# Weights packed on the host, one contiguous run for each partition of a load

### What does this kernel compute?

```python
def peer_ffn(h, w_q, sub_keys, u_tab, v_tab):
    ...
        q = (xc @ w_q).reshape(t, PEER_HEADS, 2, PEER_QDIM // 2)
        sc = jnp.einsum('thpc,hpnc->thpn', q, sub_keys).astype(jnp.float32)
        v_half, i_half = lax.top_k(sc, PEER_TOPK_HALF)
    ...
        top_s, pos = lax.top_k(cand, PEER_TOPK)
        expert = jnp.take_along_axis(cand_idx, pos, axis=-1)
        g = jax.nn.softmax(top_s, axis=-1)
        u = u_tab[expert]
        act = jax.nn.gelu(jnp.einsum('thkd,td->thk', u, xc).astype(jnp.float32), approximate=False)
        w = (g * act).astype(xc.dtype)
        return jnp.einsum('thk,thkd->td', w, v_tab[expert])
```

### What was edited?

Before, a load read its block out of the weight matrix as it stands: for every partition up to four separate runs of one row's 512 columns (2 KB; for `w_up` eight runs of 256 columns, in two DMAs). Now the host writes each weight matrix anew as a sequence of units, one for each load, in the order partition, row block, column; a load is then one DMA whose source is contiguous and gives each partition one run (8 KB for a unit of four blocks by 512 columns). Where a unit has fewer than 512 columns its blocks now lie side by side in the slot, and the matmul reads them there. The sub-keys, biases and gathers are as before, and so is the order of the loads.

```diff
+def packed(name, w):
+
+    parts = []
+    for (c0, k0), _ in UNITS[name].items():
+        n = dict(WEIGHTS[name][1])[c0]
+        block = w[:, 128 * k0:128 * k0 + 512, :]
+        cols = [block[:, :, c0:c0 + n]]
+        if name == "w_up":
+            cols.append(block[:, :, D_FF + c0:D_FF + c0 + n])
+        unit = np.concatenate(cols, 2)
+        unit = unit.reshape(len(w), -1, 128, unit.shape[2]).transpose(0, 2, 1, 3)
+        parts.append(unit.reshape(len(w), -1))
+    return np.concatenate(parts, 1)
...
             elif s[0] == "up" and (s[1], s[2]) != (0, 1):
-                loads += [(("up", s[1], g), 2) for g in range(2)]
+                loads += [(("up", s[1], g), 1) for g in range(2)]
...
                 for k in range(k0, k0 + nk):
-                    ins = pe.e.matmul(ps, lhs(k), slot[s][:, k - k0, 0:n], start=(k == 0), stop=(k == kt - 1))
+                    r = 2048 * s + n * (k - k0)
+                    ins = pe.e.matmul(ps, lhs(k), wring[:, r:r + n], start=(k == 0), stop=(k == kt - 1))
...
-            def weights(key, parts):
+            def weights(key, name, l, n):
+
                 s, _ = w_at[key]
                 if w_before[key]:
                     sp.wait_ge(*w_free[w_before[key]])
-                for col, w, r0, nk, c0, n in parts:
-                    src = w[r0:r0 + 128 * nk, c0:c0 + n].rearrange("(k p) n -> p k n", p=128)
-                    sp.e.dma_start(slot[s][:, 0:nk, col:col + n], src).then_inc(w_landed[s], 16)
+                at, cols = UNITS[name][n]
+                sp.e.dma_start(wring[:, 2048 * s:2048 * s + cols], a[name][l, at:at + 128 * cols].rearrange(
+                    "(p c) -> p c", p=128)).then_inc(w_landed[s], 16)
```

More of the change, by code:

```diff
@@ L39, with places @@
 SPOTS = {0: (0, 512), 512: (1536, 64), 640: (512, 512), 1152: (1664, 64), 1224: (1024, 512), 1736: (1792, 512)}
+WEIGHTS = {"w_ada": (D, [(512 * i, 512) for i in range(12)]), "w_out": (512, [(0, 512), (512, 512)]),
+           "w_up": (D, [(256 * i, 256) for i in range(11)]), "w_down": (D_FF, [(0, 512), (512, 512)]),
+           "w_in": PROJ["win"], "hyb_w_in_2": PROJ["hyi"], "hyb_w_out_2": PROJ["hyo"], "mla_w_in_2": PROJ["mli"],
+           "mla_w_uq_2": PROJ["muq"], "mla_w_ukv_2": PROJ["mkv"], "mla_w_out_2": PROJ["mlo"], "peer_w_q_2": PROJ["wq"]}
+def places():
+    units = {}
+    for name, (K, cols) in WEIGHTS.items():
+        at, units[name] = 0, {}
+        for c0, n in cols:
+            for k0 in range(0, K // 128, 4):
+                wide = min(4, K // 128 - k0) * (2 * n if name == "w_up" else n)
+                units[name][(c0, k0)] = (at, wide)
+                at += 128 * wide
+    return units
+UNITS = places()
+def packed(name, w):
[10 more added lines that the diff above has]
+    return np.concatenate(parts, 1)
 def by_vector(j):
@@ L1455, in ada @@
             def ada(i, g):
-                weights(("ada", i, g), [(0, a["w_ada"][0], 512 * g, 4, 512 * i, 512)])
+                weights(("ada", i, g), "w_ada", 0, (512 * i, 4 * g))
                 if (i, g) == (2, 1):
@@ L1480, in mm @@
                     return
-                K, cols = PROJ[name[0]]
+                cols = PROJ[name[0]][1]
                 w = {"win": "w_in", "dn": "w_down", "hyi": "hyb_w_in_2", "hyo": "hyb_w_out_2", "mli": "mla_w_in_2",
@@ L1484, in mm @@
                 l = name[2] if name[0] == "wq" else 0
-                weights(("mm", name, c, k0), [(0, a[w][l], 128 * k0, min(4, K // 128 - k0), *cols[c])])
+                weights(("mm", name, c, k0), w, l, (cols[c][0], k0))
             def wout():
                 for c in range(2):
-                    weights(("wout", c, 0), [(0, a["w_out"][0], 0, 4, 512 * c, 512)])
+                    weights(("wout", c, 0), "w_out", 0, (512 * c, 0))
             def up(ch, half):
@@ L1493, in up @@
                     for g in range(2):
-                        weights(("up", ch, g), [(0, a["w_up"][0], 512 * g, 4, 256 * ch, 256),
-                                                (256, a["w_up"][0], 512 * g, 4, D_FF + 256 * ch, 256)])
+                        weights(("up", ch, g), "w_up", 0, (256 * ch, 4 * g))
             def gains2():
@@ L1506, in down @@
                 for k0 in range(0, 22, 4):
-                    weights(("down", k0), [(0, a["w_down"][0], 128 * k0, min(4, 22 - k0), 512, 512)])
+                    weights(("down", k0), "w_down", 0, (512, k0))
             def keys(t, l):
@@ L1609 @@
     given.update(shape_constants())
+    for name in WEIGHTS:
+        given[name] = packed(name, np.asarray(given[name]))
     for name, value in given.items():
```

### Where does the old version spend its time?

The page is one execution under the profiler, slowest core; times in us unless marked ns, Lnnn a source line. Parts: engine busy times, 40 slices in busy tenths (PEclk is TensorE's granted clock), DMA queues, the critical chain, the costliest instruction groups (busy, mean ns, idle before and its releaser), DMA issues.

```text
span 2249.7 us, 15893 instructions
## 1 busy us (share of the span) xinstructions
PE 1697.7 (75%) x4674; PEld 856.8 (38%) x4674; DVE 1354.5 (60%) x3240; ACT 383.8 (17%) x922; POOL 1152.8 (51%) x1028
## 2 busy tenths in 40 slices
PE   3997999998368778875786787768777875667656
PEld 1475886454124333332343333324343432222222
DVE  6654431142895565797546569954565797565654
ACT  1022000122011222211222221111221211111111
POOL 0000000000667566575656767775677677777775
PEclk9968999987689888897899998789899998888899
DMA  9841664273899988997999999999999999999998
GB/s 349 310 154 60 211 219 160 101 255 132 288 336 350 395 299 329 402 385 252 372 377 387 357 403 404 341 346 383 396 346 359 378 352 345 374 403 409 406 407 322
DMA packets 255011, 722.88 MB, mean 321 GB/s; under 512 B 24558, under 2 KB 49742, under 8 KB 254286
## 3 DMA queue, kind: packets, MB, share of 16 engines
q0 software_dynamic: 147456, 536.94, 62.8%
q1 hardware_dynamic: 107470, 184.93, 23.0%
HBM read 720.74 MB, written 1.05 MB: 321 GB/s over the span
## 4 chain that ended last, share of the span: by engine, by line
PE 45%; DVE 17%; POOL 16%; DMA 11%; issue 7%; ACT 3%; SPq 1%; DVEq 0%; ACTq 0%; POOLq 0%
POOL gring L1550 16%; PE PS L555 14%; PE PS L737 8%; DMA gring<-in_peer_v_dram,sel_idx 8%; PE PS L738 7%; PE PS L667 7%; DVE gring L1396 4%; PE PS L498 3%; PE PS L640 2%; DVE xs L1415 2%; PE PS L604 2%; DMA gring<-in_peer_u_dram,sel_idx 2%; PE PS L621 1%; ACT diags L971 1%; DVE work L1204 1%
## 5 line engine op out<-in xcount | busy, mean ns | idle before, releaser
L1550 POOL DMA_INDIRECT gring<-in_peer_u_dram,sel_idx x512 | 585.5, 1144 | 794.6 <-DVE sel_g L1389 573.8
L737 PE MATMUL PS<-gring,diags 128*128 128x512 f32 x768 | 484.0, 717 | 434.5 <-ACT diags L971 237.5
L1396 DVE CUSTOM_DVE_ANT_0 gring<-gring,hs 128x1024 f32<-128x1024 f32 x512 | 618.6, 1221 | 293.6 <-DMA gring<-in_peer_u_dram,sel_idx 292.3
L1550 POOL DMA_INDIRECT gring<-in_peer_v_dram,sel_idx x512 | 567.1, 1108 | 284.7 <-PE PS L738 154.9
L738 PE MATMUL PS<-gring,diags 128*128 128x512 f32 x768 | 450.0, 671 | 0.0
L555 PE MATMUL PS<-wring,hTs 128*128 128x512 f32 (+3 forms) x968 | 413.5, 577 | 10.9 <-DMA wring<-in_hyb_w_in_dram 4.2
L737 PEld LDWEIGHTS PS<-gring,diags 128*128 128x128 f32 x768 | 148.4, 219 | 668.4 <-issue 387.3
L555 PEld LDWEIGHTS PS<-wring,hTs 128*128 128x128 f32 x968 | 181.7, 197 | 224.0 <-issue 222.9
L738 PEld LDWEIGHTS PS<-gring,diags 128*128 128x128 f32 x768 | 169.2, 220 | 227.3 <-issue 227.3
L971 ACT ACTIVATE diags<-consts,acts 128x128 f32<-128x128 f32 x384 | 136.5, 394 | 357.7 <-PE PS L738 317.3
L1415 DVE SCALAR_TENSOR_TENSOR xs<-gring,acts,xs 128x1024 f32<-128x1024 f32 x128 | 164.2, 1283 | 35.7 <-DMA gring<-in_peer_v_dram,sel_idx 28.3
(11 more groups left out here) (178 smaller groups left out, 1122.1 us busy)
## 6 DMA issues: line engine op xcount, KB each, us to landing
wring<-in_peer_w_q_dram SPq DMA_DIRECT2D x32, 1024.0 KB, 12.9
wring<-in_w_ada_dram SPq DMA_DIRECT2D x24, 1024.0 KB, 10.2
wring<-in_w_up_dram SPq DMA_DIRECT2D x44, 512.0 KB, 5.0
wring<-in_hyb_w_in_dram SPq DMA_DIRECT2D x20, 1024.0 KB, 8.6
wring<-in_w_in_dram SPq DMA_DIRECT2D x10, 1024.0 KB, 7.4
wring<-in_w_down_dram SPq DMA_DIRECT2D x10, 1024.0 KB, 4.9
wring<-in_hyb_w_out_dram SPq DMA_DIRECT2D x8, 1024.0 KB, 17.8
gring<-in_peer_u_dram,sel_idx POOLq DMA_INDIRECT x512, 6.6
```

Source lines behind the costliest of these rows:

```text
L737: pe.e.matmul(ybank[0], d, row[i % NG][:, 0:512], start=first, stop=last)
L1396: e.tensor_tensor_reduce(row[i % NG], row[i % NG], h[t], 1.0, 0.0, ALU.mult, ALU.add, acts[:, c:c + 1]).then_inc(dotted, 1)
L1550: gp.e.indirect_dma_start(out=row[i % NG], out_offset=None, in_=table, in_offset=bass.IndirectOffsetOnAxis(ap=sel_idx[:, c:c + 1], axis=0) ...
```

### What were the times without the change?

| | |
|---|---|
| time, median of 3 (lowest, highest) | 2252.57 us (2250.88, 2253.04) |
| profiled execution: time, span | 2251.6 us, 2249.7 us |
| busy: TensorE, VectorE, GpSimd, ScalarE | 75%, 60%, 51%, 17% |
| moved by DMA | 722.88 MB in 255011 packets |
| queue of the gathers (q0) | 536.94 MB, 62.8% of 16 engines' time |
| queue of the weights and other plain loads (q1) | 184.93 MB in 107470 packets, 23.0% |

### What was predicted before the run?

Bound by TensorE and VectorE projection work up to about 590 us, then by DMA engines 93 to 99% busy with gathers; 2252.6 less 6 (5 gather stage, 1 start) gives 2246.5 us, range 2220 to 2264.

### Faster or slower?

The kernel needs nearly the same time, 0.48% more.

| | before | after |
|---|---|---|
| time, median (lowest to highest) | 2251.19 us (2240.64 to 2261.98) | 2261.28 us (2248.81 to 2272.30) |
| executions | 26 | 26 |
| span, granted clock of the profiled execution | 2249.7 us, 0.886 | 2259.3 us, 0.881 |

The ratio is 1.0048, with a 95% interval of 1.0034 to 1.0062: about 10 us slower. The forecast was 2246.5 us. Every ratio here is of fast executions alone; only one kernel, the second measurement with 2 KB everywhere, had slow ones, two of its twelve (2673 and 5644 us), and its median is 2255.74 us with them, 2250.84 us without. A trace shows a single execution: those of before and after, 2251.6 and 2261.3 us, took about the median of their kernel.

What follows compares the result with a forecast made beforehand.

Steps and rivals of the forecast that it cites:

- Small packets use DMA time badly, by some 3%: Gather stage, 1729 to 1792 us: weight bytes moved at 23.7 GB/s per engine, against 24.3 for 4 KB gather rows.
- the estimated 100: Gather stage: roughly 100 MB of weights estimated to load there, the base of the 8 us saving.
- The forecast's last sum: Whole kernel: 2252.6 us less 6 (5 for the gather stage, 1 for the start), given as 2246.5 us.
- Closing this saves 8 us of DMA time, and 5 of it count for the end: Gather stage: closing the 3% saves about 8 us of 250 us DMA time; 5 counted, as other waits share the path.
- The named way to the other side: Gather stage: 8 KB weight packets delay gathers, VectorE's 292.3 us wait grows some 5%, to about 2267 us; slower 0.23.
- slower: Whole kernel: the outcome of a longer time, chance 0.23, beside faster 0.47 and within 0.2% 0.30.
- A faster landing buys at most 4.2 us, 1 us for the start: TensorE's projection line: of 10.9 us waits 4.2 are on the weight ring, the most to gain; 1 us counted.

Runs made afterwards that it cites:

- the second measurement with 2 KB everywhere: Packed units with all weights in runs of 2 KB, measured again against the kernel before the change: 2250.84 us, ratio 1.0026 [0.9998, 1.0053].

### Why was the prediction wrong?

The forecast was a little faster, 2246.5 us; the kernel became slower, 2261.3 us, ratio 1.0048 [1.0034, 1.0062]. The main cause is that the DMA engines, shared by weight loads and gathered expert rows, gave the weights a larger part while both were pending, and the rows, which the rest waits for, a smaller one: gathers 252 GB/s beside weights at 139 before, 176 beside 223 after. Putting 2 KB runs back for the weights of the second transformer block alone, 71 of 98 MB of which load beside the gathers, took the kernel to 2245.8 us, ratio 0.9983 [0.9954, 1.0012], and the split to 249 and 143 GB/s. The opposite, long runs only for the second block, gave 2265.3 us, 1.0068 [1.0038, 1.0097]; 2 KB runs for both blocks, in the same rounds, 2253.3 us.

- **"Small packets use DMA time badly, by some 3%": right in direction, too small.** In the gather stage (600 to 1960 us) a 2 KB weight packet took 88 ns before, an 8 KB one 321 ns after: 23.4 and 25.5 GB/s for an engine, 9% apart. The weights' queue fell from 23.0% to 20.9% of the engines' time. Beside the gathers that freed 15 us of DMA time (195.7 to 180.6 us for each engine), not 8, though the weights there were 71 MB and not the estimated 100, which is about the whole second block. (The forecast's last sum, 2252.6 - 6, is 2246.6.)
- **"Closing this saves 8 us of DMA time, and 5 of it count for the end": this step failed.** DMA time was saved and none of it came out. A DMA share of 0.99 was read as a path bound by DMA throughput, in which any freed time shortens the end. But the gathers are started only as the ten row buffers come free, so the path runs through rows landing, their readers, and the buffers. At 686 to 740 us the engines moved more (21.48 MB against 20.87) and the rows less (12.77 against 14.36); that stretch cost 6.6 us. A second such stretch, 1156 to 1214 us, cost 7.4 us: GpSimd waited 26.7 us for buffers at 1150 to 1220 us where it had waited 16.6, and the DMA share over 1156 to 1216 us fell from 1.03 to 0.96. With 2 KB runs back for the second block the two stretches cost 2.1 and 0.7 us.
- **The named way to the other side, "weights get two thirds of an engine where they had one third, gathers land in bursts, VectorE's wait grows by 5%, about 2267 us": this is what happened, if less of it.** The weights' part of the bytes, where both ran, went from 36% (139 of 391 GB/s) to 56% (223 of 399), VectorE's wait for expert rows from 292.3 to 304.1 us (4%). But that wait varies with the execution traced (287.1 us with long runs only for the second block, the slowest variant), so the 4% is near the forecast 5% in part by luck. All of "slower" was given 0.23 where it should have been the likeliest case: the trace before already showed that the weights were hardly waited for (10.9 us at the projections, 4.2 of it for a weight) and the rows were, so a shift of share to the weights could only cost. The Trainium skill, page "DMA: Bandwidth & Descriptors", section "Queues, rings and completion order", says that each DMA engine goes round its queues packet by packet and drains a whole packet before it switches. The traces agree in direction: the ratio of gathers to weights was 1.8 with 2 KB runs, 1.1 with 4 KB, 0.8 with 8 KB. One 4 KB row for one run by turns would give 2, 1 and 0.5, an estimate by that page's rule. How many descriptors a packet holds, which the page gives too, no run here shows. With 4 KB runs the split lay between, but the time didn't: ratio 1.0048 [1.0020, 1.0076], as with 8 KB.
- **"A faster landing buys at most 4.2 us, 1 us for the start": the bound held, the 1 us was too small.** The first gather started 3.0 us sooner, but this varies: in the traces of variants with the same first block it was from 3.0 us sooner to 2.0 us later. That anything of it reaches the end isn't shown (ratio 0.9983 with the loss taken away, in an interval that holds 1).
- **Left open.** TensorE was busy 5.2 us longer (1697.7 to 1702.9) at a granted clock of 0.881 against 0.886; whether a part of the loss goes through the clock, or the lower clock follows from the waits, wasn't tried. The packed order with 2 KB runs throughout measured 1.0032 [1.0006, 1.0059] and 1.0026 [0.9998, 1.0053], although its traces, both of unusually quick executions, show no lag of the gathers; if that cost is real, it isn't explained. With 8 KB runs for the hybrid layer's weights alone, of the second block, the ratio was 1.0039 [1.0016, 1.0062], more than the 6.2 us that the one burst with long runs cost, and the traced execution made those up. How a lag in a burst reaches the end is not resolved.

### What carries over to other kernels?

Where two streams share the DMA engines, the length of a run can also set who gets them: here, beside gathers of 4 KB rows, the weights took 36% of the bytes with 2 KB runs and 56% with 8 KB runs, from the stream that the path waits for. Ask first which of the two is waited for; give long runs to loads that have the engines to themselves (here the first block), and beside a critical stream try runs shorter than its packets (here 2 KB beside 4 KB; 4 KB runs already cost as much time as 8 KB). A DMA share near 1 doesn't make freed DMA time a gain: see what lets the critical transfers start.

### What was not expected of the hardware?

With the engines to themselves, 8 KB runs moved about 6% more than 2 KB runs: the second to ninth of the slices of 0 to 225 us, while `w_ada` streams in, read 396 to 427 GB/s after, and 382 to 408 before. Lines of before, then after (40 slices of 5.6 us each, GB/s):

```profile
GB/s 120 398 396 387 408 403 382 387 402 210 159 95 398 386 370 222 306 368 387 407 392 379 204 0 72 116 186 15 175 0 184 3 0 12 313 51 3 0 0 37
```

```profile
GB/s 138 422 422 422 396 424 427 417 417 7 186 201 386 351 341 296 277 419 418 411 418 221 147 1 186 41 146 98 92 0 186 0 0 106 269 0 3 0 3 157
```

Up to 440 us a single engine's packet took from 51 ns for 1 KB (nearly all of them `w_up` before, 19.9 GB/s) to 333 ns for 8 KB (after, 24.6 GB/s).
